# Prompt attention: branch coefficients turned once and spread over the features by one product

### What is the reference?

```python
p_c = masked_softmax(jnp.einsum('bqghd,bngd->bghqn', qg, kc) * scale, mask_c)
o_c = jnp.einsum('bghqn,bngd->bqghd', p_c.astype(vc.dtype), vc)
...
o_s = jnp.einsum('bghqk,bgqkd->bqghd', p_s.astype(vg.dtype), vg)
...
o_w = jnp.einsum('bghql,blgd->bqghd', p_w.astype(vw.dtype), vw)
g = gates.reshape(b, qb, 3, NSA_KV_HEADS, NSA_HG, 1)
o = g[:, :, 0] * o_c + g[:, :, 1] * o_s + g[:, :, 2] * o_w
```

### What does the change do?

The coefficient buffer gets 32 columns for each branch, zeroed once, of which 8 are used. `turn_coef` becomes one transpose into 32 partitions. VectorE (`widen`) repeats that 4 times along the free axis and multiplies it by a mask, so that in block hh only the two heads hh and 4 + hh stay. One unit later `spread_coef` multiplies the result, 32 rows and 512 columns, by a 32 x 128 matrix of ones and zeros that puts each head on the 64 partitions of its half. The matrix and the mask come in one DMA at the start of the stage, for which TensorE and VectorE wait; the transposed coefficients take a turn of banks 4 and 5 of their own.

```diff
--- before.py
+++ after.py
@@ -73,13 +73,14 @@
     _at += _w
 F_WIDTH = _at
 F_COLS["fold"] = (F_WIDTH, F_WIDTH + SH)
+F_COLS["half"], F_COLS["pick"] = (F_WIDTH + SH, F_WIDTH + SH + P), (F_WIDTH + SH + P, F_WIDTH + SH + P + HG)
 B_COLS = {"ident": (0, 128), "causal": (128, 256), "old": (256, 384), "cmp": (384, 384 + 8 * NCP),
           "new": (384 + 8 * NCP, 384 + 8 * NCP + 64), "later": (704, 832), "laterb": (832, 864)}
 B_WIDTH = 864
 
 
 def shape_constants():
-    f = np.zeros((P, F_WIDTH + SH), np.float32)
+    f = np.zeros((P, F_COLS["pick"][1]), np.float32)
     p = np.arange(P)
 
     def put(a, cols, name, v):
@@ -100,6 +101,8 @@
     g = (p // (HG * DS)) % G
     put(f, F_COLS, "own", g[:, None] == np.arange(G)[None, :])
     put(f, F_COLS, "fold", (p % 32)[:, None] == np.arange(SH)[None, :])
+    put(f, F_COLS, "half", (p < H)[:, None] & (p[:, None] // HG == p[None, :] // HD))
+    put(f, F_COLS, "pick", (p < H)[:, None] & (p[:, None] % HG == np.arange(HG)[None, :]))
     b = np.zeros((P, B_WIDTH), np.float32)
     put(b, B_COLS, "ident", np.eye(P))
     put(b, B_COLS, "causal", np.where(p[None, :] <= p[:, None], 0, NEG))
@@ -921,11 +924,11 @@
 
     units = attention_units()
     at = {u: n for n, u in enumerate(units)}
-    fins = {n: [] for n in range(len(units))}
+    turns, fins = {n: [] for n in range(len(units))}, {n: [] for n in range(len(units))}
     for i in range(NTP):
-        fins[at["att", i, 0, 0]].append((i, 0))
-        fins[at["att", i, 1, 0]].append((i, 1))
-        fins[at["cmp", i + 1, 0, 0] if i + 1 < NTP else len(units) - 1].append((i, 2))
+        for kind, n in enumerate((at["att", i, 0, 0], at["att", i, 1, 0], at["cmp", i + 1, 0, 0] if i + 1 < NTP else len(units) - 1)):
+            turns[n].append((i, kind))
+            fins[min(n + 1, len(units) - 1)].append((i, kind))
     closes = {}
     for i in range(NTP):
         closes[at["cmp", i, 0, 0]] = (i, 0)
@@ -947,7 +950,7 @@
         before.append(max(earlier) if earlier else None)
     heads_done = [sum(1 if u[0] == "cmp" else 2 for u in units[:n + 1]) for n in range(len(units))]
 
-    groups, slot, engine_of, order_of, totals, closing = {}, 0, [], [], [0, 0], {}
+    groups, slot, engine_of, order_of, totals, turning, closing = {}, 0, [], [], [0, 0], {}, {}
     engine_of.append(0)
     order_of.append(1)
     totals[0] = 1
@@ -961,11 +964,12 @@
             engine_of.append(eng)
             totals[eng] += 1
             order_of.append(totals[eng])
-        for f in fins[n]:
-            closing[f] = len(engine_of)
-            engine_of.append(1)
-            totals[1] += 1
-            order_of.append(totals[1])
+        for eng, table, some in ((0, turning, turns[n]), (1, closing, fins[n])):
+            for f in some:
+                table[f] = len(engine_of)
+                engine_of.append(eng)
+                totals[eng] += 1
+                order_of.append(totals[eng])
 
     with ExitStack() as ctx:
         def sb(name, shape, dt=F32):
@@ -973,7 +977,9 @@
         p, pT = sb("p_att", [P, 2, G, 1024]), sb("p_T_att", [P, 8, 512])
         scaled, coefT = sb("o_scaled", [P, 2, 3, 512]), sb("coef_T", [P, 2, 512])
         mx, neg = sb("row_max_cmp", [P, 2, H]), sb("neg_max_att", [P, 4, G])
-        den, coef = sb("den_att", [P, 2, 3, H]), sb("coef_att", [P, 2, 3, H])
+        den, coef = sb("den_att", [P, 2, 3, H]), sb("coef_att", [P, 2, 3, 32])
+        spread, wide = sb("spread", [32, P + HG]), sb("coef_wide", [32, 2, HG, P])
+        spread_in, coef_zeroed = new_sem(nc, "att_spread_in"), new_sem(nc, "att_coef_zeroed")
         names = ("scores", "neg_ready", "p_ready", "turned", "copied_dve", "copied_act", "pv_done", "coef_ready", "o_scaled", "o_joined")
         s_done, neg_ready, p_ready, t_done, copied_dve, copied_act, pv_done, coef_ready, o_scaled, o_joined = \
             (new_sem(nc, "att_" + s) for s in names)
@@ -988,6 +994,10 @@
             return e.ps[:, b[0]:b[-1] + 1, :].rearrange("p b n -> p (b n)")[:, 0:counts[n] * P]
 
         with nc.Block() as block:
+            @block.sync
+            def _(sp):
+                sp.dma_start(spread[:, :], e.k_f32[0:32, F_COLS["half"][0]:F_COLS["pick"][1]]).then_inc(spread_in, 16)
+
             @block.tensor
             def _(pe):
                 def scores(n):
@@ -1031,15 +1041,17 @@
 
                 def turn_coef(i, kind):
 
-                    g = closing[i, kind]
+                    g = turning[i, kind]
                     pe.wait_ge(coef_ready, 3 * i + kind + 1)
                     wait_copied(pe, g - 2)
-                    for hh in range(HG):
-                        for half in range(G):
-                            h = half * HG + hh
-                            c = coef[:, i % 2, kind, h:h + 1].broadcast_to([P, HD])
-                            last = mm(nc, e.ps[half * HD:(half + 1) * HD, 4 + g % 2, hh * P:(hh + 1) * P], c, e.ident, True, True)
-                    last.then_inc(t_done, 1)
+                    nc.tensor.transpose(e.ps[0:32, 4 + g % 2, 0:P], coef[:, i % 2, kind, :], e.ident).then_inc(t_done, 1)
+
+                def spread_coef(i, kind):
+
+                    g = closing[i, kind]
+                    wait_copied(pe, turning[i, kind])
+                    wait_copied(pe, g - 2)
+                    mm(nc, e.ps[:, 4 + g % 2, :], spread[:, 0:P], wide[:, (3 * i + kind) % 2, :, :].rearrange("p h t -> p (h t)"), True, True).then_inc(t_done, 1)
 
                 def values(n):
                     kind, i, br, hh = units[n]
@@ -1064,6 +1076,7 @@
                 for hh in range(HG):
                     last = nc.tensor.transpose(e.ps[:, 4, hh * TS:(hh + 1) * TS], A.o_smp[:, hh * P:(hh + 1) * P], e.ident[0:TS, 0:TS])
                 last.then_inc(t_done, 1)
+                pe.wait_ge(spread_in, 16)
                 scores(0)
                 for n in range(len(units)):
                     if n + 1 < len(units):
@@ -1073,8 +1086,10 @@
                         values(n - 1)
                     if n + 1 == len(units):
                         values(n)
+                    for f in turns[n]:
+                        turn_coef(*f)
                     for f in fins[n]:
-                        turn_coef(*f)
+                        spread_coef(*f)
 
             @block.scalar
             def _(act):
@@ -1116,6 +1131,7 @@
             @block.gpsimd
             def _(pool):
                 link = make_link(pool, e.pool_step, e.pool_n)
+                nc.gpsimd.memset(coef[:, :, :, :], 0.0).then_inc(coef_zeroed, 1)
                 for i in range(NTP):
                     o = scaled[:, i % 2, 0, :]
                     pool.wait_ge(o_scaled, 3 * i + 2)
@@ -1150,7 +1166,7 @@
                 def close(n):
 
                     i, kind = closes[n]
-                    c = coef[:, i % 2, kind, :]
+                    c = coef[:, i % 2, kind, 0:H]
                     dve.wait_ge(p_ready, heads_done[n])
                     if kind == 0:
                         link(nc.vector.tensor_reduce(c, p[:, n % 2, 0, 0:H * NCP].rearrange("p (h n) -> p h n", h=H), AX.X, ALU.add))
@@ -1163,6 +1179,13 @@
                         last = nc.vector.tensor_scalar(c, c, e.F["valid"], None, ALU.mult)
                     last.then_inc(coef_ready, 1)
 
+                def widen(i, kind):
+
+                    g = turning[i, kind]
+                    dve.wait_ge(t_done, g + 1)
+                    nc.vector.tensor_tensor(wide[:, (3 * i + kind) % 2, :, :], e.ps[0:32, 4 + g % 2, 0:P][:, None, :].broadcast_to([32, HG, P]),
+                                            spread[:, P:P + HG][:, :, None].broadcast_to([32, HG, P]), ALU.mult).then_inc(copied_dve, 1)
+
                 def scale(i, kind):
 
                     q = 3 * i + kind
@@ -1172,6 +1195,8 @@
                         dve.wait_ge(o_joined, i - 1)
                     nc.vector.tensor_tensor(scaled[:, i % 2, kind, :], e.ps[:, 6 + q % 2, :], coefT[:, q % 2, :], ALU.mult).then_inc(o_scaled, 1)
 
+                dve.wait_ge(coef_zeroed, 1)
+                dve.wait_ge(spread_in, 16)
                 dve.wait_ge(t_done, 1)
                 z = A.oT[:, :, TP:T]
                 nc.vector.tensor_tensor(z, e.ps[:, 4, 0:HG * TS].rearrange("p (h t) -> p h t", h=HG), z, ALU.mult).then_inc(copied_dve, 1)
@@ -1185,6 +1210,8 @@
                             copy_group(mine[x])
                     if n in closes:
                         close(n)
+                    for f in turns[n] if n >= 0 else []:
+                        widen(*f)
                     for f in fins[n] if n >= 0 else []:
                         scale(*f)
     end_block(nc)
```

### What did one profiled run look like?

One profiled execution on the slowest core, in us unless ns is written; L12 is line 12 of the kernel. 1 busy time (PEld: TensorE's weight loads), 2 busy tenths in 40 slices (PEclk: granted clock), 3 DMA queues, 4 the chain that ended last, 5 costly groups with the idle time before them and its releaser, 6 DMA issues. The chain is left out here.

```text
span 2151.6 us, 25397 instructions
## 1 busy us (share of the span) xinstructions
PE 1876.8 (87%) x10730; PEld 1266.2 (59%) x10730; DVE 693.7 (32%) x1200; ACT 524.9 (24%) x1001; POOL 286.9 (13%) x209
## 2 busy tenths in 40 slices
PE   4499949699889799979997959997999999978795
PEld 4245537366666566656665547774668855534694
DVE  1321110256555234434443231114301124432524
ACT  1400110155444321123343200015311112320004
POOL 1011000011100000024453420000000000010410
PEclk9699979889999899999998979998999999988898
DMA  9101083100000101200001454333110010004312
GB/s 345 72 0 68 1 204 84 42 1 2 1 1 1 44 20 40 98 4 1 1 1 30 124 175 149 110 121 143 40 39 20 20 40 1 1 30 137 120 40 81
DMA packets 116901, 131.83 MB, mean 61 GB/s; under 512 B 15926, under 2 KB 93912, under 8 KB 116148
## 3 DMA queue, kind: packets, MB, share of 16 engines
q1 hardware_dynamic: 95572, 104.94, 15.3%
q10 hardware_dynamic: 20864, 25.17, 3.4%
q0 software_dynamic: 352, 0.10, 0.1%
HBM read 104.83 MB, written 27.43 MB: 61 GB/s over the span
## 5 line engine op out<-in xcount | busy, mean ns | idle before, releaser
L154 PE MATMUL banks<-h_T,w_xbc 128*128 128x352 f32 x576 | 170.9, 460 | 0.0
L154 PE MATMUL banks<-w_attn,h_T 128*128 128x512 f32 (+5 forms) x432 | 160.1, 533 | 0.0
L154 PEld LDWEIGHTS banks<-h_T,w_xbc 128*128 128x128 f32 x576 | 109.5, 190 | 60.9 <-issue 0.6
L154 PE MATMUL banks<-w_r,h_T 128*128 128x512 f32 (+1 forms) x288 | 129.0, 602 | 0.0
L154 PE MATMUL banks<-w_z_b,h_T 128*128 128x512 f32 (+1 forms) x288 | 126.2, 597 | 0.0
L154 PE MATMUL banks<-w_qkv,h_T 128*128 128x256 f32 (+1 forms) x576 | 125.6, 380 | 0.5 <-ACT h_T L2045 0.5
L154 PEld LDWEIGHTS banks<-w_attn,h_T 128*128 128x128 f32 (+1 forms) x432 | 78.5, 183 | 80.3 <-issue 63.5
L154 PEld LDWEIGHTS banks<-w_qkv,h_T 128*128 128x128 f32 (+1 forms) x576 | 103.9, 181 | 22.4 <-issue 2.6
L154 PE MATMUL banks<-h_T,w_qkv 128*128 128x352 f32 x384 | 114.5, 460 | 0.0
L1143 DVE TENSOR_REDUCE neg_max_att<-banks 128x1 f32<-128x640 f32 (+7 forms) x128 | 89.2, 702 | 73.7 <-PE banks L154 73.4
L154 PE MATMUL banks<-conv_T,out_even_w 128*128 128x352 f32 x288 | 92.0, 470 | 14.2 <-DMA out_even_w<-in_w_out_even_dram 12.9
(11 more groups left out here) (427 smaller groups left out, 2977.4 us busy)
## 6 DMA issues: line engine op xcount, KB each, us to landing
out_even_w_mod<-in_w_mod_dram ACTq DMA_DIRECT2D x8, 2048.0 KB, 9.5
h_T<-x_T_save SPq DMA_DIRECT2D x2, 4224.0 KB, 16.8
w_qkv<-in_w_in_odd_dram SPq DMA_DIRECT2D x8, 1024.0 KB, 5.4
w_xbc<-in_w_in_even_dram SPq DMA_DIRECT2D x6, 1024.0 KB, 5.3
x_T_save<-x_T SPq DMA_DIRECT2D x1, 4224.0 KB, 23.6
x_T_save<-h_T SPq DMA_DIRECT2D x1, 4224.0 KB, 19.2
xin<-in_x_prompt_dram SPq DMA_DIRECT2D x2, 2048.0 KB, 16.0
h_T<-in_w_mod_dram SPq DMA_DIRECT2D x2, 2048.0 KB
```

Source lines behind the costliest of these rows:

```text
L154: return nc.tensor.matmul(out, lhsT, rhs, start=start, stop=stop, skip_group_check=True)
```

### How long did it take before?

| what | value |
|---|---|
| time, median of 3 runs | 2158.56 us |
| time of the profiled execution | 2153.33 us |
| its span in the trace | 2151.6 us |
| TensorE products busy, whole span | 1876.8 us (87%) |
| TensorE products busy, 434 to 732 us (prompt attention) | 273.94 of 298 us |
| VectorE busy there | 161.54 us |
| ScalarE busy there | 150.13 us |
| granted TensorE clock there | 0.98 |
| TensorE idle there, waits for other engines | 21.9 us |

### What did the forecast say?

TensorE was taken to bound the prompt attention, busy for 273.9 of 298 us. The terms 1.5 + 3 + 2.2 + 1 gave +7.7 us, about 2165 us, with a range of 2154 to 2177 us.

### Faster or slower?

Run time went up by 0.87%.

The changed kernel took 2175.2 us, the median of 4 runs (2165.3 to 2183.5), against 2156.3 us before: a ratio of 1.0087, with a 95% interval of 1.0044 to 1.013. Six more runs of the same kernel later gave a median of 2173.5 us against 2157.9 us (27 runs), a ratio of 1.0076 (1.0047 to 1.0104). The change made the kernel some 0.8% slower.

What follows compares the result with a forecast made beforehand.

Steps and rivals of the forecast that it cites:

- the waits and the two ends: Attention stage: 3 us for the later spreading product, 2.2 us for the load at the start, about 1 us at the end.
- TensorE pays 1.04 instead of 0.98 us for each branch and tile, +1.5 us over the stage: Attention, 24 times: a 0.15 us transpose and a 0.89 us product replace eight products of 0.98 us; +1.5 us.
- 640 columns are no cheaper than 1024: TensorE, each branch and tile: the columns counted promise a gain, but the time goes from 0.98 to 1.04 us.
- 32 input rows take as long as 128: Spreading product: assumed to take as long on 32 input rows as on 128, 0.89 us for 512 float32 columns.
- The mask step is hidden in long units, and 3 us are lost in short ones and at the bank pair: VectorE's 0.69 us step has slack; the later spreading product costs 3 us in the first tiles and at the shared banks.
- the rival by which all 24 mask steps show: Mask step holds up the row maxima: 16.6 us rather than 3, giving 2180 us; slower had chance 0.30.
- a way to faster: A shift of the alternating copies takes away part of TensorE's 22 us of waits; faster had chance 0.06.
- The load costs 2.2 us at the start: Stage's start: TensorE waits 2.8 us for a small load, with 0.6 us of other work to hide it; +2.2 us.
- The end costs about 1 us: Stage's end: transpose, mask and product in series, 0.15 + 0.69 + 0.89 - 1.04 us and two handovers, about +1 us.
- Nothing else changes: Outside the attention stage the forecast had no term; its sum of +7.7 us lies all in the stage.

### Why was the prediction right in its range and wrong in its terms?

The forecast was 2165 us, with a range of 2154 to 2177 us and "no change by half a per cent" as the likeliest outcome. The kernel took 2175.2 us, 18.9 us more than before where 7.7 were forecast. It is in the range, near its upper end (two of the four executions lie above it), and 0.8% slower, which had been given 3 chances in 10. Added to the 2158.56 us of before, the forecast's own terms give 2166.3 us and not 2165.

The main cause is TensorE's own time. The attention stage got 9.8 us longer: TensorE was busy for 284.0 instead of 277.3 us, +6.8, and idle for 3.0 us more. The forecast had 1.5 us for the first and 6.2 us for the waits and the two ends, so a term that was far too small met terms that were too large. That their sum of 7.7 us came near the stage's 9.8 is luck.

**TensorE pays 1.04 instead of 0.98 us for each branch and tile, +1.5 us over the stage.** This is the step that failed: right in sign, too small by a factor of four or five. That 640 columns are no cheaper than 1024 was right. The old eight products write the two feature halves in turn, 64 output columns of the array each, and overlap: 16 records of 128 columns in 0.98 us. One product after the other they would take about 1.8 us, an estimate from the 0.446 us of a 512-column record. The Trainium skill, "TensorE: Matmul & The Clock Gate", section "Part 3: Packing small matmuls — row/col tiling", says that products in different tiles of the array run concurrently; this trace agrees, with 0.98 us for 1.8 us of single products. Three things were missed. The new product kept the next work back for 1.05 us, not 0.89. The old products also began 0.11 us before the value products ahead of them would have given way to other work (1.14 against 1.25 us), so that taking them out saved only about 0.87 us; both are 64 output columns wide, which is the likely reason but not shown to be it. And the transpose, forecast at 0.15 us, cost 0.12 us, but 0.21 us in the 7 places where a spreading product came right behind it. For the 12 closings of four tiles at a clock of 1.00 these prices add up to 12 x 0.18 + 8 x 0.12 + 4 x 0.21 = 4.0 us (an estimate); TensorE was busy there for 3.9 us more. With the eight products put back in the new place, and all else left, the stage shrank by 2.8 us (314.4 to 311.6) and TensorE's busy time by 2.8 us. The other 4.0 us of busy time go with the transposes, some 3.5 us by their starts (an estimate), though no run leaves them out.

**32 input rows take as long as 128.** Wrong, and against the expected side. With the same product padded by zero rows to 128 input rows the time from its start to the next work's fell from 1.05 to 0.97 us, and to 0.86 us behind a transpose; each of four tiles with three such products got 0.5 us shorter. So the 0.89 us of the forecast is met by a 128-row product, and only in that place. The Trainium skill, on the same page, in its section "Why this matters for your kernels", gives a single product on 32 rows the time of one on 128. Here the measurement decides: it was 0.08 us more, among neighbours that use 128 rows.

**The mask step is hidden in long units, and 3 us are lost in short ones and at the bank pair.** The first half was right. With the step cut from 0.68 to 0.28 us, three of the long tiles moved by at most 0.01 us; TensorE waited for it once, 0.8 us at the stage's end. So the rival by which all 24 mask steps show (16.6 us) did not come about. The waits behind the bank pair were over-sized: idle time grew by 3.0 us in all, 1.1 of it for the load and 0.8 for the mask step at the end, which leaves 1.1. That is the shift of the alternating copies: TensorE waited 16 instead of 12 times for VectorE's copies, which stand behind a row maximum. The forecast had named such a shift only as a way to faster. With the old sharing put back TensorE waited 1.6 us less but was busy for 1.1 us more, and the stage got only 0.5 us shorter.

**The load costs 2.2 us at the start.** Over-sized: it released TensorE 1.7 us after its issue, not 2.8, and cost 1.1 us of idle time.

**The end costs about 1 us.** Right: from the last coefficients' first step on TensorE to the next stage it was 6.0 us before (729.23 to 735.22) and 7.1 us after (738.94 to 746.06).

**Nothing else changes.** The forecast had no term outside the stage, yet the medians differ by 15.6 to 18.9 us and the stage by 9.8. One line with a common slope through the 84 executions with a recorded clock, time against the mean granted clock of each, gives 1.7 us for 0.001 of clock, and at a like clock of 0.934 it puts before at 2156.9 and after at 2169.6 us, 12.7 us apart. Of these, 2.9 us are outside the stage's 9.8; in the two traces 1.0 us lies ahead of the stage and 1.1 behind it, and what they are stays open. The other 3 to 6 us come with a lower clock: 14 of 30 executions of the kernels with the 32-row product had 0.930 or less, against 2 of 54 of those without it. (The changed kernel itself had 4 of 10, before 1 of 39; the rest are variants.) In two traces, of kernels with a cut product or a cut mask step, the clock was at 0.50 for 20 to 24 us more near the stage's start. That the 32 input rows are the cause is suggested by these counts and not shown. No trace of the unaltered changed kernel had the long low stretch in the stage; in the one with a mean of 0.932 the added low clock lay in the norm between the layers and some 1240 us behind the stage, where the attention plays no part. And short falls to 0.50 inside the stage, of some 3 us, stand also in the traces of before (near 455 us) and of the product padded to 128 rows (near 692 us).

### What carries over to other kernels?

Before small products are replaced by one large one, read from the trace what the group costs from its start to the start of the next work: here products that fill different halves of the array overlapped, so that 1024 of their columns took 0.98 us where a transpose and 512 columns took 1.17. Price the new one in the same way, with the step ahead of it and the one behind it, and not by the pace of an unbroken stream. Look also at how early the work ahead gives way: products that overlap with it are worth less than they seem to take. Where an engine's time sets the pace of a stage, a few tenths of a microsecond at each of 24 places (here 6.8 us in all) are worth more attention than one load at the start (1.1 us).

### What did the runs show of the hardware?

- A float32 product of 512 columns on 32 input rows, 128 output columns wide, took 1.05 us from its start to that of a 128-row product; padded to 128 rows it took 0.97 us, and 0.86 us right behind a transpose. The transpose right ahead of it took 0.21 us in the first case and 0.12 in the second. The rows alone do not explain that: ahead of eight products with 128 rows and 64 output columns it took 0.21 us too. A product of 128 columns on 32 rows took 0.41 us.
- Behind value products with 64 output columns, other products with 64 output columns began 0.11 us earlier than products with 128 or a transpose into 32 did: 1.14 against 1.25 us behind the same 20 records.
- The granted clock of TensorE was 0.50 (1.2 GHz) at the start of the stage, after 15 us without work. It was 1.00 (2.4 GHz) 12 us later in the trace of after. With the mask step cut it rose only after 36 us; with the product cut it rose after 12 us, fell back, and was at 0.50 for 20 us more. TensorE was busy for all of the 24 or 20 us in question.
- A DMA of 32 rows of 528 bytes released its waiting engine 1.7 us after its issue, one of 128 such rows 1.9 us.
